# Triangular inverse in 64- and 32-wide TensorE tiles, the gates' stage inside the odd projection, and the delta rule's first slots reordered

**Profiler page.** The page is one execution under the profiler, slowest core; times in us unless marked ns, Lnnn a source line. Parts: engine busy times, 40 slices in busy tenths (PEclk is TensorE's granted clock), DMA queues, the critical chain, the costliest instruction groups (busy, mean ns, idle before and its releaser), DMA issues. The chain is left out here.

```text
span 3217.7 us, 53834 instructions
## 1 busy us (share of the span) xinstructions
PE 2983.6 (93%) x19892; PEld 2614.5 (81%) x19892; DVE 1609.9 (50%) x2528; ACT 1214.5 (38%) x2892; POOL 859.2 (27%) x1223
## 2 busy tenths in 40 slices
PE   7999999979999989999799999999749999997999
PEld 5777899958888867655799999999649999995766
DVE  4653134068888844311555555531047777764251
ACT  5521111169999834422221212111135555552000
POOL 2330000046666621221000000000057676751020
PEclk9999999989999989999899999999869999998999
DMA  4343111182242087896421212122144445435243
GB/s 128 118 146 114 43 44 44 54 202 88 69 96 51 8 259 225 287 331 199 157 80 60 80 60 80 60 80 73 38 117 122 108 122 149 111 96 164 79 135 111
DMA packets 403888, 368.91 MB, mean 115 GB/s; under 512 B 84172, under 2 KB 328081, under 8 KB 398501
## 3 DMA queue, kind: packets, MB, share of 16 engines
q1 hardware_dynamic: 389977, 330.42, 34.6%
q0 software_dynamic: 10240, 33.56, 3.1%
q10 hardware_dynamic: 3440, 1.88, 0.3%
HBM read 251.13 MB, written 114.84 MB: 114 GB/s over the span
## 5 line engine op out<-in xcount | busy, mean ns | idle before, releaser
L1944 PE MATMUL D_ps_y<-D_xT_hi,D_w_hi 128*128 128x416 f32 x1280 | 453.0, 354 | 9.5 <-DVE D_xT_lo L2080 9.5
L1945 PE MATMUL D_ps_y<-D_xT_lo,D_w_hi 128*128 128x416 f32 x1280 | 449.3, 351 | 0.0
L1946 PE MATMUL D_ps_y<-D_xT_hi,D_w_lo 128*128 128x416 f32 x1280 | 448.9, 351 | 0.0
L1040 DVE TENSOR_TENSOR_SCAN B_left<-B_ps_z,B_left,B_one 128x512 f32<-128x512 f32 (+3 forms) x272 | 289.8, 1110 | 19.3 <-ACT B_ps_z L1001 17.0
L1088 POOL TENSOR_TENSOR B_a<-B_take,B_left 128x512 f32<-128x512 f32 (+3 forms) x272 | 256.0, 959 | 140.3 <-PE B_ps_a L953 80.6
L1944 PEld LDWEIGHTS D_ps_y<-D_xT_hi,D_w_hi 128*128 128x128 f32 x1280 | 240.7, 188 | 12.1 <-issue 9.6
L1946 PEld LDWEIGHTS D_ps_y<-D_xT_hi,D_w_lo 128*128 128x128 f32 x1280 | 240.8, 188 | 3.2
L1945 PEld LDWEIGHTS D_ps_y<-D_xT_lo,D_w_hi 128*128 128x128 f32 x1280 | 241.3, 189 | 2.0
L999 ACT ACTIVATE B_take<-B_ps_z,B_bias 128x512 f32<-128x512 f32 (+3 forms) x320 | 209.1, 654 | 25.1 <-PE B_ps_z L943 18.1
L938 PE MATMUL B_ps_z<-B_qk 128*128 128x128 f32 (+3 forms) x928 | 192.1, 339 | 20.8 <-DVE B_bias L1026 20.1
L1744 POOL MEMSET G_ones<- 128x128 f32 x1 | 0.2, 206 | 786.8 <-POOLq L129 786.8
(11 more groups left out here) (418 smaller groups left out, 6877.0 us busy)
## 6 DMA issues: line engine op xcount, KB each, us to landing
scratch_strips<-D_out SPq DMA_DIRECT2D x32, 1040.0 KB, 4.8
scratch_turned<-A_turned SPq DMA_DIRECT2D x64, 256.0 KB, 2.9
D_w_raw<-in_w_in_odd SPq DMA_DIRECT2D x32, 512.0 KB, 5.9
B_qk<-scratch_turned SPq DMA_DIRECT2D x30, 384.0 KB, 11.4
scratch_mixT<-A_gate SPq DMA_DIRECT2D x8, 1040.0 KB, 3.9
D_xT_lo<-scratch_xT SPq DMA_DIRECT2D x5, 1664.0 KB, 15.5
A_x<-in_x_prompt SPq DMA_DIRECT2D x16, 512.0 KB, 3.8
C_pg_held<-in_cache_k SPq DMA_DIRECT2D x32, 256.0 KB, 3.6
```

Of the source, the lines that this page charges most:

```text
L1040: dve.tensor_tensor_scan(buf[:, hh, at:at + w][:, ::-1], p_z[n % Z][:, 0:w][:, ::-1], one[:, 0:1].to_broadcast([P, w]), buf[:, hh, at + w: ...
L1944: pe.matmul(dst, w_hi[:, slot, k, :], xT_hi[:, k, cols], start=(k == 0), stop=False)
L1945: pe.matmul(dst, w_hi[:, slot, k, :], xT_lo[:, k, cols], start=False, stop=False)
L1946: mm = pe.matmul(dst, w_lo[:, slot, k, :], xT_hi[:, k, cols], start=False, stop=(k == KC - 1))
```

**Timings so far.**

| | us |
|---|---|
| median of 3 runs | 3215.88 (3214.15 to 3220.6) |
| the profiled execution | 3219.4, its span 3217.7 |
| TensorE busy | 2983.6, 93% of the span |
| VectorE, ScalarE, GpSimd busy | 50%, 38%, 27% |
| stage G, first to last barrier | 2310.2 to 2330.1 |
| stage E, first slots | 2330.1 to 2392.2 |
| stage E, slots with level products | 2392.2 to about 2915 |

**Reference program.**

```python
beta = jax.nn.sigmoid(b)
g = -jnp.exp(a_log) * jax.nn.softplus(a + dt_bias)          # "the gates"; gc is its cumulative sum in a chunk
decay = jnp.where(incl, jnp.exp(gc[..., :, None] - gc[..., None, :]), 0.0)
lmat = jnp.where(strict, einsum('nbhid,nbhjd->nbhij', kb, kc) * decay, 0.0)
tmat = triangular_solve(eye + lmat, eye, lower=True, unit_diagonal=True)
u, w = tmat @ (vc * bc), tmat @ (kb * exp(gc))
def step(S, xs):
    v_new = u_i - w_i @ S
    o = (q_i * exp(g_i)) @ S + att @ v_new
    S = S * exp(g_last) + (k_i * exp(g_last - g_i)).T @ v_new
```

**Patch.**

- **Inverse in array tiles.** The level of 16 becomes `block_x` and `block_y`: the two 64 x 64 diagonal blocks of each head apart, in tiles of 64 rows by 64 columns of the array. The level of 32 becomes `quarter_x` and `quarter_y`, with 32 x 32 tiles; the level of 64 becomes `half_x` and `half_y`, 64 x 64. The last two read the triangle `ln` itself, and only one mask (`nm`) is left for GpSimd. Results are kept in `uf`, now two deep, and `tt`.
- **Gates in D.** Stage G is gone. The `ba` columns are projected after 26 strips, its steps stand behind the strips that follow, and its tiles lie in `ext`.
- **First slots of E.** `exponent_l` of items 0 to 7 is on VectorE, `e_l` has two buffers, and `decay_l` stands behind `squares` there. The first four items' 16 x 16 blocks are solved in one piece, in slot -3. k of item 0, the identity and `mask_l` are loaded during D. The zeroing of `ut0` goes from VectorE to GpSimd, at half its size.

```diff
--- before.py
+++ after.py
@@ stage_d
+        BA = NCV + 2
+        ZS = [c if c < BA else c + 1 for c in range(NST)]
...
             for c in range(NCV, NST):
-                body(c, c % 2, c // 2)
+                q = ZS[c]
+                if c == BA:
+                    gates()
+                body(c, q % 2, c // 2, q=q)
+                if c == BA:
+                    turn_gates()
+                if c == BA + 1:
+                    gate_sums()
+                if c == BA + 2:
+                    gate_rows()
...
@@ stage_e, sync
             load_a(0)
+            load_a(1)
             load_all(sp, s_in, loads)
             for w in slots:
-                if real(w + LA + 2):
+                if real(w + LA + 2) and w + LA + 2 > 1:
                     load_a(w + LA + 2)
+                if w == -3:
+                    load_b(0)
+                    load_z(0)
...
@@ stage_e, tensor
+            def block_x(w):
+                for hf in range(2):
...
+                    r = rows(hf)
+                    for u in range(U):
+                        mm = pe.matmul(p_l[hf][r, u * HF:(u + 1) * HF], nm[r, w % 2, u, r],
+                                       ut0[r, w // SW % 2, w % SW * U + u, 0, :], start=True, stop=True)
                     mm.then_inc(s_x[hf], 1)
...
+            def quarter_x(w):
+                for hf in range(2):
+                    pe.wait_ge(s_ut[hf], (5, 3)[hf] * w + 2)
+                for u in range(U):
+                    for hf in range(2):
+                        even, odd = slice(hf * HF, hf * HF + QT), slice(hf * HF + QT, hf * HF + HF)
+                        mm = pe.matmul(p_l[hf][even, u * QT:(u + 1) * QT], ln[odd, w % LR, u, even], uf[odd, w % 2, u, odd],
+                                       start=True, stop=True)
...
+            def half_x(w):
...
+                for u in range(U):
+                    mm = pe.matmul(p_l[0][0:HF, u * HF:(u + 1) * HF], ln[HF:P, w % LR, u, 0:HF], uf[HF:P, w % 2, u, HF:P],
+                                   start=True, stop=True)
...
@@ stage_e, scalar
                 if real(a):
-                    decay_l(a)
+                    if a >= LA:
+                        decay_l(a)
                     act.wait_ge(s_tk, a + 1)
                     squares(p_a, junk_k, ssk[:, a, :], s_sqk)
+                    if a < LA:
+                        decay_l(a)
...
@@ stage_e, vector
             def solve_part(w, n):
                 s, at = (w + 4) // SW, (w + 4) % SW
-                if at < 2 and 0 <= s < NW // SW:
+                if s == 0:
+                    if w == -3 and n == 2:
+                        for i in range(1, BK):
+                            solve(0, i)
+                elif at < 2 and 0 < s < NW // SW:
                     for i in PARTS[3 * at + n]:
                         solve(s, i)
...
+            def quarter_g(w):
+                for hf in range(2):
+                    even = slice(hf * HF, hf * HF + QT)
+                    dve.wait_ge(s_x[hf], (3, 2)[hf] * w + 2)
+                    dve.tensor_copy(a5[even, :, :], p_l[hf][even, 0:U * QT].rearrange("p (u i) -> p u i", u=U)).then_inc(
+                        s_gm[hf], 1)
...
@@ stage_e, gpsimd
-                for n in which:
-                    pool.tensor_tensor(nm[:, w % 2, n, :, :], ln[:, w % LR, :, :],
-                                       levels[:, n, :].unsqueeze(1).to_broadcast([P, U, P]), ALU.mult).then_inc(s_nm, 1)
+                pool.tensor_tensor(nm[:, w % 2, :, :], ln[:, w % LR, :, :],
+                                   level4[:, :].unsqueeze(1).to_broadcast([P, U, P]), ALU.mult).then_inc(s_nm, 1)
@@ build
-            stage_g(nc, io, cat, ba, gd)
```

More of the change, by code:

```diff
@@ L19 @@
+import itertools
 from contextlib import ExitStack
@@ L2087, in _ @@
             split_w(NCV + 1, 1, NCV // 2)
             rows(NCV - 1)
-            for c in range(NCV + 2, NST):
-                split_w(c, c % 2, c // 2)
-            split_w(NST, 0, NST // 2, m=2 * H1)
-def stage_e(nc, io, cat, gd, ahead):
+            for q in range(NCV + 2, NST + 1):
+                split_w(q, q % 2, q // 2, m=2 * H1 if q == BA else P)
+                if q == BA + 2:
+                    softplus()
+                if q == BA + 3:
+                    sums_out()
+                if q == BA + 4:
+                    grow_out()
@@ L2108, in stage_e, with _ @@
+        @block.gpsimd
+        def _(pool):
+            pool.wait_ge(s_ro, 2 * NCV)
+            pool.memset(ones, 1.0).then_inc(s_one, 1)
+            pool.memset(bt[:, NT, :], 0.0).then_inc(s_one, 1)
+def stage_e(nc, io, cat, gd, early, ahead):
     with Stage(nc, "E") as st:
@@ new lines, in half_x, with half_y @@
+            def half_x(w):
+                pe.wait_ge(s_ut[0], 5 * w + 4)
+                pe.wait_ge(s_ut[1], 3 * w + 3)
+                for u in range(U):
+                    mm = pe.matmul(p_l[0][0:HF, u * HF:(u + 1) * HF], ln[HF:P, w % LR, u, 0:HF], uf[HF:P, w % 2, u, HF:P],
+                                   start=True, stop=True)
+                mm.then_inc(s_x[0], 1)
+            def half_y(w):
+                pe.wait_ge(s_gm[0], 3 * w + 3)
+                for u in range(U):
+                    mm = pe.matmul(p_l[0][0:HF, u * HF:(u + 1) * HF], tt[0:HF, u, :], a6[:, u, :], start=True, stop=True)
+                mm.then_inc(s_y[0], 1)
@@ L2414, in _ @@
                 if real(lv_w):
-                    level_x(lv_w, 0)
+                    block_x(lv_w)
                 if real(a):
@@ L2418, in _ @@
                 if real(lv_w):
-                    level_y(lv_w, 0)
+                    block_y(lv_w)
                 if real(w):
@@ L2422, in _ @@
                 if real(lv_w):
-                    level_x(lv_w, 1)
+                    quarter_x(lv_w)
                 if real(b):
@@ L2426, in _ @@
                 if real(lv_w):
-                    level_y(lv_w, 1)
+                    quarter_y(lv_w)
                 if real(w):
@@ L2434, in _ @@
                 if real(lv_w):
-                    level_x(lv_w, 2)
+                    half_x(lv_w)
                 if real(b):
@@ L2439, in _ @@
                 if real(lv_w):
-                    level_y(lv_w, 2)
+                    half_y(lv_w)
                 if real(w):
```

528 lines of the change are left out of this document (301 added, 227 removed).

**Forecast.** TensorE, busy 93% of the span, was taken as the bound, with 82 us around G and E's first slots where it mostly stood still. 12.9 + 13.4 + 30 + 15 = 71 off 3219.4, less 3.5: 3146 us (3115 to 3188).

**Effect.** Change in run time: -1.7%.

The changed kernel took 3159.01 us (median of 4 runs, 3157.36 to 3160.7) against 3215.02 (4 runs, 3213.51 to 3220.6): a ratio of 0.9827, 95% interval 0.9813 to 0.9842. The forecast was 3146, the range 3115 to 3188. The profiled execution took 3158.1 us, its span is 3156.4, so 61.3 less than before, where the sum said 71.

The account below looks back on a forecast made before the run.

Parts of the forecast that it names:

- the levels' 45 us: Stage E, first level product to start of the last item's `v_new`: gain of 30 from tiles plus 15 from VectorE and GpSimd.
- Gates in D: Between D and E: stage G's 19.9 us go, less 2.9 of TensorE work and a store tail; gain 12.9 us.
- First slots: E's first transfer to first level product: 48.7 us against 62.1, slots of 3.5 us; gain 13.4 us.
- the wait for item 6's row: E's first slots: item 6's cumulative row, issued behind the gather, takes 4.6 us to land; VectorE's solve stands behind it.
- The inverse in tiles: TensorE in E's slots: 14.2 us a slot against 15.15, 0.95 less, so 30 us in 32 slots.
- rival B: Tiled steps in E: a 64-wide instruction costs what a full one does, its weight load unhidden; 3255 us, chance 0.07.
- VectorE and GpSimd, 15 us: E's solve slots: fewer masks and sums shorten VectorE's work; 15 of 49 us of idle TensorE and low clock return.
- Rival A: E's slots gain nearly nothing, VectorE holding solve slots at their old length; only the start gains: 3175 to 3190, chance 0.19.
- rival C: Shape changes and short waits bring TensorE to half level for long stretches, some 12 us a slot; slower, chance 0.04.
- the signs of being wrong: 64-wide starts over 0.09 us apart, `vn` to `vn` over 15 us, or granted clock in E under 0.97.

Follow-up runs that it names:

- e1: The changed kernel with stage G standing alone behind D again, as before the change: 3171.48 us.
- e10: The changed kernel with SyncE's loads of k and the cumulative row of item 6 issued ahead of the first gather instead of behind it: 3153.5 us.
- e8: The changed kernel with two more masked triangles a slot on GpSimd, written to a tile nobody reads: 3180.98 us.
- e12: The kernel before the change with one masked triangle for all three levels, two masks left out, output not the reference's: 3196.37 us.
- e9: The changed kernel with six more unread fp32 products on TensorE before `quarter_y`, in the 14 slots with a solve: 3153.89 us.
- e4: The changed kernel with products of the two 64 x 64 tiles alternating in `block_x` and `block_y`: 3158.7 us.

**Why the prediction was right, and where it missed.**

The time came out within the range, and so did the lengths of the gates, the first slots and a slot without a solve. The split of the levels' 45 us didn't: the forecast had 30 for the tiles and 15 for the masks, and the runs show 4 to 10 for the tiles and 21 to 27 for the masks. That these two misses go opposite ways, and that the end gave 5.9 us that no term held, is luck.

- **Gates in D**: 12.9 forecast, 12.7 in the trace, 12.5 by e1. The mechanism is right, tail and all; that the numbers agree to a few tenths is partly chance, since D itself varies by 8 us between traces.
- **First slots**: 13.4 against 12.0. `ln` to `ln` 3.3 us (forecast 3.5), gather 19.2 us from E's start (18.6), the wait for item 6's row as described; e10 removed it for 5.1 us. What was missed is small: `nbeta` and `ngc` at 1.88 us beside GpSimd's memset, and TensorE at half level for the first product.
- **The inverse in tiles**: 15.15 to 14.2 forecast, 14.12 measured, in a slot without a solve. 64-wide instructions 0.058 us apart, as interpolated: rival B is out. A change of shape costs more, 0.14 us: 14.12 less 8.0 for the full array, 3.57 for the 64-wide, 0.71 for the small ones and 0.19 of wait leaves 1.65 for twelve. It was paid by an overlap that I had denied `block_x` and `block_y`: even in sequence the last of one tile run beside the first of the other (16 starts of `block_x` in 0.74 us, not 0.87). The 30 us took that slot's gain times 32; with the masks held alike the tiles brought 3.8 us (before against e8) and 9.6 (e12 against the changed kernel).
- **VectorE and GpSimd, 15 us**: this is the step that failed, in what it stands for more than in its size. It took the slots with a solve as full slots plus a stall that would shrink. The masks indeed returned 20 us of VectorE time, worth 21 us of time in e12 and 27 in e8. But TensorE's idle time didn't shrink, it went from 31.8 to 37.2 us. I had priced the wait before `quarter_y` at 0.15 us from its cover in a slot without a solve, and had not asked what stands ahead of the copies on VectorE in the others: in slots with a solve its first part and the wait for its blocks (16.6 us, where the old form had 24.4), and in the slots ahead of them `on`, which waits for GpSimd (12.3 us, where the old form had 2.8). And the clock came on top: 27.4 us more at half level, some 14 us of time. 17.0 of the 27.4 lie behind waits in the levels, and e9 shows that they go where the waits are filled. The other 10.4 are the stretch from the first slots, which lasts 13.4 us into the levels and not 3.0; it lasts 3.3 to 5.0 in the four kernels whose tiles alternate and 10.8 to 15.9 in the others with tiles, and why stays open. 45 less 14 is the 31 that was measured, but that is no proof, since neither the 30 nor the 15 came as forecast.
- **Rival A** described the mechanism (VectorE holds the solve slots), rival C the clock; I gave them 0.19 and 0.04 as whole outcomes, and both came as parts. Of the signs of being wrong, only the last (clock in E under 0.97) came up: 0.94. VectorE's solve products of 1 us and more went from 17 to 3, not to none.
- **The end**, 5.9 us, wasn't forecast and isn't explained. TensorE was at half level there for 41.0 us before and 34.9 after, 3 us of it. Two traces of the old form had 305.6 and 303.1, the twelve with the tiles 298.8 to 301.1; no run was spent on it. Without it the 71 would have been missed by 15.6.

**What to carry to other kernels.**

A chain of small dependent steps through TensorE and another engine is priced in every kind of slot, and above all where that other engine is fullest: what stands ahead of each copy in its queue decides, its waits for third parties included. A copy of 0.6 us that another engine waits for belongs ahead of batch work. Look at the granted clock behind each wait: here those of 1.5 to 2.6 us were followed by stretches at half level, and so cost more than their length. And when one engine's work shrinks, test the removal alone before crediting the rewrite that made it possible: two masks less gave 21 us in the old inverse, where the whole change gave 30.6 in the levels.

**What the runs showed of the hardware.**

- Matmuls 64 x 64 with 64 columns in one array tile start 0.058 us apart, 32 x 32 with 32 columns 0.032, full ones with 128 columns 0.11; so over these three the distance goes nearly with the columns.
- Two tiles of 64 x 64 on the diagonal run side by side when their products alternate: 16 starts of `block_x` in 0.46 us (e4) against 0.74 in sequence. Two of 32 x 32 start within 0.006 us of each other.
- A change between the full array and tiles costs 0.14 us in the mean.
- TensorE's half level set in during or within 2 us of waits of 1.5 to 2.6 us, eleven times in the levels of the changed kernel, and was gone in the six slots where e9 filled the wait.
- VectorE's products with two SBUF inputs took 516 and 533 ns in the mean with three of GpSimd's masks a slot (before, e8) and 332 and 338 with one (e12, changed; 325 to 386 over all kernels with one). Its reductions stayed at 239 to 240, and its sums `gm`, with one input in PSUM, at 418 (before and e12). The Trainium skill, SBUF — State Buffer, Who interferes with whom, states that conflict; the numbers are this case's.
